# A two-group streaming encoder layer on one core: value differences by tile, two pool products earlier, one-pass operands for the turns

## The chip, the cores and the metric

The kernel runs on one core of one Trainium2 chip. The metric is the device time of one execution in microseconds, median of the runs.

## What is computed

One layer for two request groups with shared weights: 1024 new rows of a prompt and 64 rows of a running sample with 512 cached K/V rows, 1024 channels, all in float32. In short:

```python
hn = norm(x) * (1 + sc1) + sh1            # sc1, sh1, ... from c @ w_mod + b_mod
u, q, k, v = split(hn @ w_in)             # 512 columns each
pool_out = pool_mixer(u, hist)            # windows 2, 4, 8, 16; 4 groups of 128 channels; @ w_pool, * scale
z = q @ k.T / 8                           # 8 heads of 64, strictly causal
a = sigmoid(z) * prod over later keys j < t of (1 - sigmoid(z_tj))
attn = a @ v
x = layer_norm(ALPHA * x + (1 + g1) * concat(pool_out, attn) @ w_out)
ff = moe(norm(x) * (1 + sc2) + sh2)       # top group of 4, then top 2 of its 4 experts, silu gates, width 256
y = layer_norm(ALPHA * x + (1 + g2) * ff)
```

The outputs are y, k and v of both groups and the last 15 pool rows. The weights a are differences of the running product S of the stay probabilities, so that a @ v can be had as S @ (differences of v along the rows) plus the last value row; the kernel does it in this way.

## The kernel before, in words

Channels lie on partitions and rows on columns in the room `proj` [128, 16, 1088] (0-3 pool, 4-7 q, 8-11 k, 12-15 v, called `vT`). It works in three blocks.

`block_a` (line 177) loads x by tiles of 128 rows (nine tiles, the last of 64 rows is the sample), normalises a tile on ScalarE or VectorE, turns it with eight TensorE transposes (`turn`, line 462, instructions at 469) into two PSUM banks, which ScalarE copies; scales and shifts it, splits it into two float32r parts, and multiplies by w_in in three products a step (`product`, line 478). Beside it the modulation vectors are computed. `plus`, an identity in float32r, is made from `ident` by ScalarE after the fifth of sixteen column blocks (line 652). The turns are of two kinds: with float32 operands and `ident`, and with float32r operands and `plus`.

`block_b` (line 904) does the attention in 56 units; a unit is a tile of query rows, a pair of heads, and up to 512 keys. Units 0 to 7 are the sample (64 new keys, then 512 cached ones, for four pairs), 8 to 11 tile 0 (128 columns), 12 to 15 tile 1 (256), 16 to 19 tile 2 (384), 20 to 23 tile 3 (512), from 24 on two units a pair. Every engine goes through a loop over u with its part: TensorE does scores(u) (line 1211), turn(u-2) of the weights (flip, line 1152), steps written out in the table `PE_BESIDE`, and values(u-3) (line 1253); ScalarE does the sigmoid of u (line 1387 or 1385), copies turn(u-2) and does the steps of `ACT_BESIDE`; VectorE does the scan of u (running product, lines 1532 to 1544), copy_att(u-3) (line 1552) and the steps of `DVE_BESIDE`. Waits on semaphores join them; within an engine the order is that of the tables. The steps that matter here:
- `TV:n` turns the value differences of tile ORDER[n] (ORDER is 8, 0, 1, ..., 7) on TensorE and copies them on ScalarE; `turn_dv` (line 1191) waits for `dv_ready`.
- `DV:0` on VectorE at u = 3 makes the differences of all 1024 prompt columns in one instruction (line 1508, called at 1653) and copies the edge column (line 1654); those of the sample's 64 columns are made at the block's start (lines 1518, 1519).
- `PM:n`, n from 0 to 11, is a product of the pool mixer (line 1189): four groups by pieces of 512, 512 and 64 columns.
- `wh:k` and `wl:k` split w_out into two parts (ScalarE line 1421, VectorE line 1558); w_out is loaded by SyncE (line 1054) once the value rows are stored.
- `M0:n`, `M1:n` and the others from unit 28 on are the output product and what follows it.

`block_c` (line 1678) turns K for output (`turn_k`, line 2377, instructions at 2381, 32 of them), makes the routing tables (VectorE from line 1938, TensorE lines 2404 to 2421), gathers rows by expert and runs a loop over 24 tiles of 128 rows: up product (line 2496), silu on ScalarE and GpSimd, two transposes of `actv` (`turn_act`, line 2470, instructions at 2475), split, down product (line 2525). Rows of x are turned in the loop with float32r operands already (line 2442).

Of the kernel before, what the change touches and what calls it, by code (L numbers as in the profile page):

```python
# [23 lines left out]
P = 128  # L24
D = 1024
# [98 lines left out]
def build(nc, x_prompt, x_sample, c_prompt, c_sample, cache_k, cache_v, state_pool,  # L124
# [11 lines left out]
    with ExitStack() as outer:  # L136
# [21 lines left out]
        with ExitStack() as mid:  # L158
# [7 lines left out]
            block_a(nc, ident, plus, mhalf, psum, proj, utail, exs, mod_d, x_prompt, x_sample, c_prompt,  # L166
# [6 lines left out]
        block_c(nc, over, we_rooms, ident, plus, mhalf, psum, proj, old_room, wgr, blog, blog_last, gather, rs_hn2, last_hn2, last_shift,  # L173
# [3 lines left out]
def block_a(nc, ident, plus, mhalf, psum, proj, utail, exs, mod_d, x_prompt, x_sample, c_prompt, c_sample,  # L177
            w_mod, b_mod, w_in, state_pool, stage, cache_k, wp, psc, wgr, blog, vprev,
            w_pool, pool_scale, w_group, w_router, b_group, b_router, cache_v):
    with ExitStack() as ctx:  # L180
# [33 lines left out]
        xp = arena[:, 0:PT * D].rearrange("p (t d) -> p t d", d=D)  # L214
        xT = arena[:, PT * D:PT * D + KC * NT].rearrange("p (k c) -> p k c", c=NT)
# [207 lines left out]
        def _(pe):  # L423
# [38 lines left out]
            def turn(t):  # L462
                r, banks = rows(t), turn_banks(t)
                pe.wait_ge(*normed(t))
                if t >= 2:
                    pe.wait_ge(xT_copied, t if t >= 6 else t - 1)
                src = xp[:, t, :] if t < PT else stage[:, 0, :]
                for k in range(KC):
                    mm = pe.transpose(banks[:, k // 4, (k % 4) * P:(k % 4) * P + r],
                                      src[0:r, k * P:(k + 1) * P], ident[0:r, 0:r])  # L470
                mm.then_inc(xT_done, 1)
# [98 lines left out]
        def _(act):  # L570

            act.wait_ge(const_ready, MODB)
# [74 lines left out]
            for m in range(FC):  # L647
# [3 lines left out]
                if m == 4:  # L651
                    act.activation(plus[:, :], ident[:, :], ACT.Copy)
# [178 lines left out]
def packed(unit):  # L831
# [72 lines left out]
def block_b(nc, over, we_raw, w_up, w_down, ident, plus, mhalf, psum, proj, proj_bits, utail, logits, fixed, mod_d, x1_d, hn2_d, ff_d, x_prompt, x_sample,  # L904
# [4 lines left out]
    with ExitStack() as ctx:  # L909
# [19 lines left out]
        edge, shift_cols = rooms(nc, ctx, ("edge", [P, 4, 2], F32), ("shift_cols", [P, KC], F32))  # L929
# [217 lines left out]
        def _(pe):  # L1147
# [43 lines left out]
            def turn_dv(n):  # L1191
                j = ORDER[n]
                r = rows(j)
                pe.wait_ge(dv_ready, 2 if n else 1)
# [297 lines left out]
        def _(dve):  # L1492
# [13 lines left out]
            def differences(lo, hi):  # L1506

                then(dve.tensor_tensor(vT[:, :, lo + 1:hi][:, :, ::-1], vT[:, :, lo:hi - 1][:, :, ::-1],
                                       vT[:, :, lo + 1:hi][:, :, ::-1], ALU.subtract))

# [5 lines left out]
            then(dve.tensor_tensor(edge[:, :, 1], vprev[:, :], vT[:, :, SEQ], ALU.subtract))  # L1516
            stage_v(0)
            differences(SEQ, NT)
            dve.tensor_copy(vT[:, :, SEQ], edge[:, :, 1]).then_inc(dv_ready, 1)
# [118 lines left out]
            for u in range(nu + LAG + 1):  # L1638
# [12 lines left out]
                for step, n in beside(DVE_BESIDE, u):  # L1651
                    if step == "DV":
                        differences(0, SEQ)
                        dve.tensor_copy(vT[:, :, 0], edge[:, :, 0]).then_inc(dv_ready, 1)
# [23 lines left out]
def block_c(nc, over, we_rooms, ident, plus, mhalf, psum, proj, old_room, wgr, blog, blog_last, gather, rs_hn2, last_hn2, last_shift,  # L1678
# [981 lines left out]
```

## Time and profile before

| | us |
|---|---|
| median of 3 runs | 828.92 (824.43 to 832.34) |
| the profiled execution | 828.35 |
| its span | 826.6 |
| TensorE busy | 786.3 |
| VectorE busy | 570.4 |
| ScalarE busy | 369.9 |

Times in the rows count from the start of the span. PE is TensorE's matmul side and PEld its weight loads; DVE is VectorE, ACT ScalarE, POOL GpSimd. A busy share counts an instruction from start to end, so pipelined matmuls can fill it with less than full work. PEclk is the granted clock of TensorE as a share of 2.4 GHz, in the page in tenths (9 is full, 5 is 1.2 GHz).

### The profile page before, as it was taken

Reading aid. Unit: us, or ns where it says so; the run is one execution under the profiler, and the core shown is the slowest. Engines: PE = TensorE matmul, PEld = TensorE weight load, DVE = VectorE, ACT = ScalarE, POOL = GpSimd, SP = SyncE. Lnnn points to the kernel's source line nnn. Section 1 sums busy time; section 2 is a strip of 40 time slices with the busy share of each in tenths; the row PEclk is TensorE's granted clock in tenths of the full one; section 3 lists DMA queues with packets and bytes.
Section 4 is the critical chain, followed back from the end, with each engine's and each line's share of the span. In section 5 each row is a group of like instructions: output and inputs, shape, how many; then the busy total and the mean of one; then the engine's idle time right before and its main releaser. Section 6 shows DMA issues by size and latency. Waiting matters only on the chain. (4 is left out here: it accounts for less than half of the span.)

```text
span 826.6 us, 13533 instructions
## 1 busy us (share of the span) xinstructions
PE 786.3 (95%) x4844; PEld 618.8 (75%) x4845; DVE 570.4 (69%) x653; ACT 369.9 (45%) x679; POOL 310.6 (38%) x261
## 2 busy tenths in 40 slices
PE   7999999999989999998999998699999999999995
PEld 4889999999956555775676787488888888888641
DVE  6769876741064794886768867979556999655178
ACT  4661221221254963444436435654454444444254
POOL 2100899960010030210000020348566788564256
PEclk9999999999995899999999998799999999999997
DMA  9957555630065540421202137967878998889695
GB/s 315 384 169 256 172 174 165 183 101 3 1 212 206 130 138 7 124 76 52 77 26 77 58 122 274 325 234 239 311 272 305 414 409 275 287 295 362 247 379 197
DMA packets 78707, 166.39 MB, mean 201 GB/s; under 512 B 7445, under 2 KB 32581, under 8 KB 76610
## 3 DMA queue, kind: packets, MB, share of 16 engines
q1 hardware_dynamic: 69418, 132.14, 46.1%
q0 software_dynamic: 8048, 29.36, 9.9%
q10 hardware_dynamic: 1192, 4.21, 1.5%
q8 instruction: 33, 0.54, 0.3%
q14 instruction: 16, 0.13, 0.0%
HBM read 132.57 MB, written 33.12 MB: 200 GB/s over the span
## 5 line engine op out<-in xcount | busy, mean ns | idle before, releaser
L2496 PE MATMUL psum<-we_hi,x_parts 128*128 x384 | 138.2, 405 | 0.8 <-ACT x_parts L2253 0.8
L2041 DVE TENSOR_TENSOR we_lo<-we_raw,we_hi 128x2048 fp32r<-128x2048 f32 x48 | 116.9, 2440 | 2.2 <-ACT we_hi L2221 0.7
L484 PE MATMUL psum<-hn_hi,w_hi 128*128 128x364 f32 (+1 forms) x380 | 91.3, 332 | 1.2 <-DVE hn_lo L710 1.1
L484 PE MATMUL psum<-hn_lo,w_hi 128*128 128x364 f32 (+1 forms) x380 | 90.3, 329 | 0.0
L484 PE MATMUL psum<-hn_hi,w_lo 128*128 128x364 f32 (+1 forms) x380 | 90.0, 328 | 0.0
L2040 DVE CAST we_hi<-we_raw 128x2048 fp32r<-128x2048 f32 x44 | 60.4, 1372 | 40.4 <-DMA we_raw<-in_w_up_dram 21.0
L2496 PEld LDWEIGHTS psum<-we_hi,x_parts 128*128 128x128 f32 x384 | 72.7, 189 | 15.6 <-issue 1.1
L1265 PE MATMUL psum<-wo_hi,mixin 128*128 128x512 f32 (+1 forms) x256 | 82.9, 395 | 1.3 <-DVE logits L1636 0.9
L2496 PE MATMUL psum<-we_lo,x_parts 128*128 x192 | 75.8, 395 | 0.0
L787 DVE SCALAR_TENSOR_TENSOR proj<-wm,cT,proj 128x2048 f32<-128x2048 f32 x28 | 73.7, 2679 | 1.5 <-DMA wm<-in_w_mod_dram 1.5
L484 PEld LDWEIGHTS psum<-hn_hi,w_hi 128*128 128x128 f32 x380 | 66.6, 189 | 5.0 <-issue 3.2
L645 ACT ACTIVATE w_hi<-w_raw 128x1024 fp32r<-128x1024 f32 x14 | 14.9, 1062 | 117.9 <-PE psum L484 117.9
L484 PEld LDWEIGHTS psum<-hn_hi,w_lo 128*128 128x128 f32 x380 | 67.0, 189 | 0.0
L484 PEld LDWEIGHTS psum<-hn_lo,w_hi 128*128 128x128 f32 x380 | 66.9, 189 | 0.0
L1138 POOL TENSOR_TENSOR rs_x<-var_x,mhalf 128x1 f32<-128x1 f32 (+1 forms) x9 | 12.0, 1334 | 137.9 <-DVE var_x L1594 137.9
L1542 DVE TENSOR_TENSOR_SCAN ring<-ring,mask 128x128 f32<-128x128 f32 (+3 forms) x64 | 49.1, 808 | 13.9 <-ACT ring L1387 13.9
L1152 PEld LDWEIGHTS psum<-plus,ring_bits 128*128 128x128 f32 (+1 forms) x332 | 32.5, 143 | 33.0 <-issue 28.6
L1387 ACT ACTIVATE ring<-psum 128x1024 f32<-128x1024 f32 (+3 forms) x48 | 39.0, 813 | 38.5 <-PE psum L1211 38.2
L1265 PEld LDWEIGHTS psum<-wo_hi,mixin 128*128 128x128 f32 (+1 forms) x256 | 46.3, 181 | 13.2 <-issue 1.7
L1211 PE MATMUL psum<-proj 64*128 64x512 f32 (+4 forms) x208 | 49.7, 555 | 0.7 <-ACT k_room L1367 0.7
L1265 PE MATMUL psum<-wo_lo,mixin 128*128 128x512 f32 (+1 forms) x128 | 49.9, 390 | 0.0
L677 DVE TENSOR_TENSOR w_lo<-w_raw,w_hi 128x1024 fp32r<-128x1024 f32 x16 | 22.0, 1375 | 40.2 <-ACT w_hi L645 40.1
(380 smaller groups left out, 1598.1 us busy)
## 6 DMA issues: line engine op xcount, KB each, us to landing
we_raw<-in_w_up_dram SPq DMA_DIRECT2D x32, 1024.0 KB, 6.5
wm<-in_w_mod_dram SPq DMA_DIRECT2D x16, 1024.0 KB, 5.5
we_raw<-in_w_down_dram SPq DMA_DIRECT2D x16, 1024.0 KB
w_raw<-in_w_in_dram SPq DMA_DIRECT2D x16, 512.0 KB, 6.4
we_raw<-ff_d SPq DMA_DIRECT2D x12, 512.0 KB, 7.3
proj<-in_x_prompt_dram SPq DMA_DIRECT2D x4, 1024.0 KB, 8.0
sc_room<-in_w_mod_dram SPq DMA_DIRECT2D x4, 1024.0 KB, 11.2
wo_raw<-in_w_out_dram SPq DMA_DIRECT2D x2, 2048.0 KB, 11.3
```

The source lines that it names most:

```text
L484: mm = pe.matmul(psum[:, 2 * c + slot, 0:n], w[:, slot, k, :], hn[:, k, t0:t0 + n], start=(k == 0 and w is w_hi and hn is hn_hi), stop=(k ...
L645: act.activation(w_hi[:, slot, :, :], w_raw[:, slot, :, :], ACT.Copy).then_inc(w_hi_ready, 1)
L677: dve.tensor_tensor(w_lo[:, slot, :, :], w_raw[:, slot, :, :], w_hi[:, slot, :, :].bitcast(F32), ALU.subtract).then_inc(w_split, 1)
L787: ins = dve.scalar_tensor_tensor(out=out, in0=w, scalar=c, in1=out, op0=ALU.mult, op1=ALU.add)
L1152: return pe.transpose(out.bitcast(F32R), bits, plus[0:r, 0:r])
L1211: mm = pe.matmul(out, qT, k, start=True, stop=True)
L1265: mm = pe.matmul(out[0:r, :], mix_room(n)[:, part, k, 0:r], w[:, k, 512 * half:512 * half + 512], start=(k == 0 and part == 0 and w is wo_ ...
L1387: act.activation(ring[0:r, u % RING, :, 0:n], psum[0:r, 2 * s:2 * s + 2, 0:n], ACT.Sigmoid, scale=-0.125).then_inc(stay_ready, 1)
L1542: ins = dve.tensor_tensor_scan(w, w, mask[0:r, end - n:end][:, ::-1], first, ALU.mult, ALU.max)
L2040: then(dve.tensor_copy(we_hi[:, a:b], raw))
L2041: dve.tensor_tensor(we_lo[:, a:b], raw, we_hi[:, a:b].bitcast(F32), ALU.subtract).then_inc(ready, 1)
L2496: mm = pe.matmul(psum[:, bank, :], x[:, s, k, :], w[:, bass.ds(at + k * 2 * DE, 2 * DE)], start=(k == 0 and x is x_hi and w is we_hi), sto ...
```

## The change

The differences are made tile by tile, `DV:n` for each of the eight prompt tiles, two units before the `TV:n` that uses them; the edge columns of all tiles are saved first, and `turn_dv` waits for the differences of its own tile. `PM:2` and `PM:3` go from units 17 and 18 to 6 and 8 and the later ones close up by about one place. The turns of x in `block_a`, of K and of `actv` in `block_c` take float32r operands (the same bits); `plus` is made at the start of ScalarE's part.

```diff
 # block_a
-                src = xp[:, t, :] if t < PT else stage[:, 0, :]
+                src = xp_bits[:, t, :] if t < PT else stage_bits[:, 0, :]
                 for k in range(KC):
-                    mm = pe.transpose(banks[:, k // 4, (k % 4) * P:(k % 4) * P + r],
-                                      src[0:r, k * P:(k + 1) * P], ident[0:r, 0:r])
+                    mm = pe.transpose(banks[:, k // 4, (k % 4) * P:(k % 4) * P + r].bitcast(F32R),
+                                      src[0:r, k * P:(k + 1) * P], plus[0:r, 0:r])
...
+            act.wait_ge(const_ready, IDENT)
+            act.activation(plus[:, :], ident[:, :], ACT.Copy)
             act.wait_ge(const_ready, MODB)
...
-                if m == 4:
-                    act.activation(plus[:, :], ident[:, :], ACT.Copy)
 # tables of block_b
 PE_BESIDE = {
-    1: "TV:0", 3: "PM:0", 4: "PM:1", 5: "TV:1", 7: "TV:2", 9: "TV:3", 10: "TV:4", 12: "TV:5", 14: "TV:6", 15: "TV:7",
-    16: "TV:8", 17: "PM:2", 18: "PM:3", 19: "PM:4", 20: "PM:5", 21: "PM:6", 22: "PM:7", 23: "PM:8", 24: "PM:9",
-    25: "PM:10", 26: "PM:11", 28: "M0:0", 29: "M1:0", 31: "M0:1", 33: "M1:1", 34: "T0:0", 35: "M0:2", 36: "T1:0",
+    1: "TV:0", 3: "PM:0", 4: "PM:1", 5: "TV:1", 6: "PM:2", 7: "TV:2", 8: "PM:3", 9: "TV:3", 10: "TV:4", 12: "TV:5", 14: "TV:6", 15: "TV:7",
+    16: "TV:8", 17: "PM:4", 19: "PM:5", 20: "PM:6", 21: "PM:7", 22: "PM:8", 23: "PM:9",
+    24: "PM:10", 26: "PM:11", 28: "M0:0", 29: "M1:0", 31: "M0:1", 33: "M1:1", 34: "T0:0", 35: "M0:2", 36: "T1:0",
...
 DVE_BESIDE = {
-    3: "DV:0", 16: "wl:0", 17: "wl:1", 18: "wl:2", 19: "wl:3", ...
+    3: "DV:1", 5: "DV:2", 7: "DV:3", 8: "DV:4", 10: "DV:5", 12: "DV:6", 13: "DV:7", 14: "DV:8", 16: "wl:0", 17: "wl:1", ...
...
 # block_b (ACT_BESIDE follows PE_BESIDE)
-        edge, shift_cols = rooms(nc, ctx, ("edge", [P, 4, 2], F32), ("shift_cols", [P, KC], F32))
+        edge, shift_cols = rooms(nc, ctx, ("edge", [P, 4, TILES], F32), ("shift_cols", [P, KC], F32))
...
-                pe.wait_ge(dv_ready, 2 if n else 1)
+                pe.wait_ge(dv_ready, n + 1)
...
-            def differences(lo, hi):
-
+            def differences(n):
+
+                j = ORDER[n]
+                lo, hi = j * P, j * P + rows(j)
                 then(dve.tensor_tensor(vT[:, :, lo + 1:hi][:, :, ::-1], vT[:, :, lo:hi - 1][:, :, ::-1],
                                        vT[:, :, lo + 1:hi][:, :, ::-1], ALU.subtract))
+                dve.tensor_copy(vT[:, :, lo], edge[:, :, j]).then_inc(dv_ready, 1)
...
-            then(dve.tensor_tensor(edge[:, :, 1], vprev[:, :], vT[:, :, SEQ], ALU.subtract))
+            dve.tensor_tensor(edge[:, :, PT], vprev[:, :], vT[:, :, SEQ], ALU.subtract)
+            by_tile = vT[:, :, 0:SEQ].rearrange("p f (i c) -> p f i c", c=P)
+            then(dve.tensor_tensor(edge[:, :, 1:PT], by_tile[:, :, 0:PT - 1, P - 1], by_tile[:, :, 1:PT, 0], ALU.subtract))
             stage_v(0)
-            differences(SEQ, NT)
-            dve.tensor_copy(vT[:, :, SEQ], edge[:, :, 1]).then_inc(dv_ready, 1)
+            differences(0)
...
                     if step == "DV":
-                        differences(0, SEQ)
-                        dve.tensor_copy(vT[:, :, 0], edge[:, :, 0]).then_inc(dv_ready, 1)
+                        differences(n)
 # block_c
-                    mm = pe.transpose(psum[0:rows(t), K_BANKS[t], f * P:(f + 1) * P], proj[:, 8 + f, t * P:t * P + rows(t)], ident[:, :])
+                    mm = pe.transpose(psum[0:rows(t), K_BANKS[t], f * P:(f + 1) * P].bitcast(F32R),
+                                      proj_bits[:, 8 + f, t * P:t * P + rows(t)], plus[:, :])
...
-                    mm = pe.matmul(psum[:, 3, k * P:(k + 1) * P], actv[:, k * P:(k + 1) * P], ident[:, :],
+                    mm = pe.matmul(psum[:, 3, k * P:(k + 1) * P].bitcast(F32R), actv_bits[:, k * P:(k + 1) * P], plus[:, :],
                                    start=(k == 0), stop=(k == 1), is_transpose=True, skip_group_check=True)
```

## Rows read from the trace of the kernel before

**Rows 1.** The page: busy time by engine, and TensorE's clock in 40 slices

```profile
PE 786.3 (95%) x4844; PEld 618.8 (75%) x4845; DVE 570.4 (69%) x653; ACT 369.9 (45%) x679; POOL 310.6 (38%) x261
...
PEclk9999999999995899999999998799999999999997
```

**Rows 2.** Windows: length, busy time by engine (count), granted clock, DMA share, GB/s

```profile
247.20:249.40 2.20, 0.04 (x2) 0.02 (x1) 2.17 (x3) 0.70 (x2) 0.00 (x0) 1.00 0.35 135
249.50:276.80 27.30, 27.30 (x182) 17.81 (x182) 13.24 (x29) 16.58 (x37) 0.00 (x0) 0.50 0.40 155
276.80:300.00 23.20, 22.33 (x168) 12.62 (x166) 22.02 (x27) 19.40 (x34) 7.76 (x13) 1.00 0.75 196
...
600.00:700.00 100.00, 100.00 (x500) 81.66 (x499) 83.68 (x46) 48.23 (x92) 73.88 (x41) 1.00 0.91 338
...
22.00:60.00 38.00, 36.96 (x314) 32.36 (x315) 24.98 (x51) 24.96 (x48) 2.56 (x2) 1.00 0.76 269
```

**Rows 3.** Timeline of VectorE: start, duration, instruction, idle before and releaser

```profile
234.07 0.40 DVE L1508 TENSOR_TENSOR proj<-proj 128x252 f32<-128x252 f32 x1
...
244.73 4.39 DVE L1508 TENSOR_TENSOR proj<-proj 128x4092 f32<-128x4092 f32 x1
249.16 0.17 DVE L1654 COPY proj<-edge 128x4 f32<-128x4 f32 x1
249.23 0.28 DVE L1532 TENSOR_TENSOR_SCAN ring<-ring,mask_two 128x64 f32<-128x64 f32 x1
...
249.62 1.28 DVE L1534 TENSOR_TENSOR_SCAN ring<-ring 128x512 f32<-128x512 f32 x1
...
277.98 1.81 DVE L1542 TENSOR_TENSOR_SCAN ring<-ring,mask 128x384 f32<-128x384 f32 x2 [1.97 <-ACT ring L1387]
```

**Rows 4.** Timelines of ScalarE and TensorE around the wait for the differences

```profile
246.81 0.60 ACT L1385 ACTIVATE ring<-psum 128x512 f32<-128x512 f32 x1 [0.94 <-PE psum L1211]
...
249.38 0.68 PE L1152 MATMUL psum<-plus,proj_bits 128*128 128x128 f32 x4 [2.16 <-DVE proj L1654]
```

**Rows 5.** VectorE's groups, 242 to 278 us: count, busy us, mean ns, idle before

```profile
L1542 DVE TENSOR_TENSOR_SCAN ring<-ring,mask 128x256 f32<-128x256 f32 x8 | 5.1, 679 | 4.8 <-ACT ring L1387 4.8
...
L1542 DVE TENSOR_TENSOR_SCAN ring<-ring,mask 128x128 f32<-128x128 f32 x8 | 3.0, 412 | 4.1 <-ACT ring L1387 4.1
...
L1552 DVE TENSOR_SCALAR proj<-psum,vlast 128x128 f32<-128x128 f32 x5 | 1.7, 335 | 0.3 <-PE psum L1253 0.3
```

**Rows 6.** DMA issues: the load of w_out, size each, us to landing

```profile
wo_raw<-in_w_out_dram SPq DMA_DIRECT2D x2, 2048.0 KB, 11.3
```

**Rows 7.** Timeline of TensorE at units 25 and 26

```profile
304.97 1.13 PE L1211 MATMUL psum<-proj 64*128 64x512 f32 x4
...
306.74 1.09 PE L1189 MATMUL psum<-proj,wp 128*128 128x512 f32 x2
307.76 1.09 PE L1253 MATMUL psum<-aT_room,dv 128*64 128x128 f32 x16
308.79 0.49 PE L1211 MATMUL psum<-proj 64*128 64x128 f32 x4
```

**Rows 8.** Timeline of TensorE: turns with ident (two passes) and plus (one)

```profile
235.34 1.21 PE L1152 MATMUL psum<-plus,proj_bits 128*128 128x128 f32 x12
...
20.54 1.04 PE L469 MATMUL psum<-ident,proj 128*128 128x128 f32 x8
...
541.00 0.80 PE L2442 MATMUL psum<-plus,xg 128*128 128x128 f32 x8
...
254.35 0.71 PE L1152 MATMUL psum<-plus,proj_bits 128*128 128x128 f32 x4
...
513.73 6.34 PE L2381 MATMUL psum<-ident,proj 128*128 128x128 f32 x32
```

**Rows 9.** Timeline: the counts' operand on VectorE and the first counting product

```profile
519.04 0.31 DVE L1978 TENSOR_TENSOR both<-e 128x144 bf16<-128x144 f32 x1
...
519.91 0.25 PE L2404 MATMUL psum<-both,ones 128*128 128x16 bf16 x4
```

More of the change, by code:

```diff
@@ L165, in build @@
             vprev = mid.enter_context(nc.sbuf_tensor("vprev", [P, 4], F32))
-            block_a(nc, ident, plus, mhalf, psum, proj, utail, exs, mod_d, x_prompt, x_sample, c_prompt,
+            block_a(nc, ident, plus, mhalf, psum, proj, proj_bits, old_bits, utail, exs, mod_d, x_prompt, x_sample, c_prompt,
                     c_sample, w_mod, b_mod, w_in, state_pool, old_room, cache_k, wp, psc, wgr, blog, vprev,
@@ L172, in build, with block_a @@
                 v_prompt, pool_prompt, v_sample, pool_sample)
-        block_c(nc, over, we_rooms, ident, plus, mhalf, psum, proj, old_room, wgr, blog, blog_last, gather, rs_hn2, last_hn2, last_shift,
+        block_c(nc, over, we_rooms, ident, plus, mhalf, psum, proj, proj_bits, old_room, wgr, blog, blog_last, gather, rs_hn2, last_hn2, last_shift,
                 logits, fixed, mod_d, x1_d, hn2_d, ff_d, w_up, w_down, ln2_g, ln2_b, k_prompt, k_sample, y_prompt, y_sample)
-def block_a(nc, ident, plus, mhalf, psum, proj, utail, exs, mod_d, x_prompt, x_sample, c_prompt, c_sample,
+def block_a(nc, ident, plus, mhalf, psum, proj, proj_bits, stage_bits, utail, exs, mod_d, x_prompt, x_sample, c_prompt, c_sample,
             w_mod, b_mod, w_in, state_pool, stage, cache_k, wp, psc, wgr, blog, vprev,
@@ L214, in block_a @@
         xp = arena[:, 0:PT * D].rearrange("p (t d) -> p t d", d=D)
+        xp_bits = proj_bits[:, :, :].rearrange("p a b -> p (a b)")[:, 0:PT * D].rearrange("p (t d) -> p t d", d=D)
         xT = arena[:, PT * D:PT * D + KC * NT].rearrange("p (k c) -> p k c", c=NT)
@@ L1675, in block_b, with block_c @@
         return hn2_of(TILES - 1), by_chunk(sh2)
-def block_c(nc, over, we_rooms, ident, plus, mhalf, psum, proj, old_room, wgr, blog, blog_last, gather, rs_hn2, last_hn2, last_shift,
+def block_c(nc, over, we_rooms, ident, plus, mhalf, psum, proj, proj_bits, old_room, wgr, blog, blog_last, gather, rs_hn2, last_hn2, last_shift,
             logits, fixed, mod_d, x1_d, hn2_d, ff_d, w_up, w_down, ln2_g, ln2_b, k_prompt, k_sample, y_prompt, y_sample):
@@ L1714, in block_c @@
         sg = sb("sg", [P, DE])
-        actv = sb("actv", [P, DE])
+        actv_bits, actv = one_room(nc, ctx, [P, DE], ("actv_bits", F32R), ("actv", F32))
         at_hi = sb("at_hi", [P, 2, P], F32R)
```

6 rows, old and new, of tables (ACT_BESIDE, DVE_BESIDE) are left out of this document.

## The prediction

> **What bounds the kernel now.** I read the page first: TensorE is busy for 95% of the span, in nearly every slice, so TensorE or its clock is where time can be had [rows 1]. The clock line shows full speed (9) everywhere but in slices 12 and 13, around 24 and in the last. The windows cut that out: from 249.50 to 276.80 us TensorE is busy without a gap, but at a granted clock of 0.50, which is its lower level of 1.2 GHz; from 276.80 on it has 1.00 (2.4 GHz) again [rows 2]. What it did just before the fall stands in the row before: in 247.20 to 249.40 it was busy for 0.04 of 2.20 us. The timeline of VectorE says why: one difference over 4092 columns a partition, 4.39 us, then an edge copy of 0.17 us, and the TensorE row that starts at 249.38 waited 2.16 us for that copy [rows 3, 4]. So one coarse VectorE instruction costs a stall of 2.2 us and, as I read it, brings on 27.3 us at half clock. At half clock TensorE paces this stretch; VectorE is busy for 13.24 of 27.30 us. In the next window, at full clock, VectorE is the pace: 22.02 of 23.20 us.
>
> **The change, part by part.** The sum is made against the profiled execution: it took 828.35 us, with a span of 826.6, beside a median of 828.92 over three runs.
>
> Value differences by tile. Removed: 4.39 + 0.17 us on VectorE at unit 3. Added: eight pairs of a difference over 508 columns and an edge copy. From 252 columns at 0.40 us and 4092 at 4.39 us [rows 3] a column costs 3.99/3840 = 1.04 ns, so 508 take 0.40 + 0.27 = 0.67 us; with the copy's 0.17 and a hand-over of 0.03 us a tile costs 0.87 us, eight of them 7.0. VectorE gains 2.4 us of work, but spread over units 3 to 14, and the turn of tile n at unit u waits only for the piece made at VectorE's unit u-2. The scan that the turn of weights at unit u also needs is of u-2 as well, so the new wait is at most 0.87 us less that turn.
>
> What the stall's going is worth is what comes due next. I take as likeliest that the clock stays at full, and then VectorE is the bound from unit 5 to the scan of unit 16. That scan starts at 277.98 now [rows 3]. After the change the scan of unit 5 can start when its sigmoid is done, 246.81 + 0.60 = 247.4 [rows 4]. From there VectorE has: scans of units 5, 6, 7 at 1.28, 0.28, 1.28 [rows 3]; of 8 to 11, two of 128 columns each, 0.74 a unit (0.41 each less their overlap), 2.96; of 12 to 15, two of 256, 1.27 a unit, 5.08 [rows 5]: together 10.9. Eight copies of attention at up to 0.33: 2.6 [rows 5]. Seven tiles' differences: 6.1. The sum is 19.6 us; with the share of idle time of the window in which VectorE is the pace now (1.18 of 23.20, rows 2) 20.6. One more delay: w_out is loaded from 249.0 and takes 11.3 us to land [rows 6], so until about 260.5; ScalarE's first cast of it stands at unit 12, which by the same sum comes before that (VectorE's part up to unit 10 ends near 257.5), and holds up the sigmoid of unit 13. A cast of about 1 us after the landing and the sigmoid bring that to 262, VectorE wants it at 261 by the sum: I take 0.9 us. So unit 16 is scanned at 247.4 + 20.6 + 0.9 = 268.9, 9.1 us earlier. TensorE would not be in the way: its 27.3 us at half clock are 13.7 at full, plus 1.5 for the two products drawn forward. From unit 16 on VectorE has the same work in the same order, so the 9.1 us are kept. Bounds for this part: if VectorE's small pieces cost nothing, 13; if the clock falls as before, the stall of 2.2 us less what the products cost there (below): -1.
>
> Two pool products drawn forward. Products 2 and 3 go to units 6 and 8, the others close up, unit 18 and unit 25 lose theirs. At units 17 to 24 VectorE is the pace and a product more or less changes nothing. At unit 25 TensorE is: scores at 304.97, the product at 306.74, the next scores at 308.79, without an idle time [rows 7]. Its product of 512 columns takes 1.0 us from start to the next start (306.74 to 307.76). VectorE's chain there gives part of it back, I take 0.8 (bounds 0 and 1.0). At half clock the two drawn forward would cost twice 1.5, 3.0 us, on TensorE.
>
> One-pass operands. I call the float32 form with `ident` two-pass and the float32r form with `plus` one-pass. Eight two-pass turns take 1.04 us, the first seven at (1.04 - 0.27)/7 = 110 ns; eight one-pass ones 0.80 us, (0.80 - 0.25)/7 = 79 ns, and a string of twelve (1.21 - 0.25)/11 = 87 ns (0.27 and 0.25 are what one takes). The gain is 23 to 31 ns each at full clock, and I take 26; at half clock one-pass turns come at (0.71 - 0.33)/3 = 127 ns against (6.34 - 0.42)/31 = 191 ns [rows 8]. The page "TensorE: Matmul & The Clock Gate" of the Trainium skill (section "LDWEIGHTS (loading the stationary operand)") says that a weight load costs its columns at 1.2 GHz, about 107 ns for 128, whatever the rest; a turn loads 128 columns, so by that rule the one-pass form would save next to nothing, and this part would be 0. The 79 to 87 ns of these rows are below the rule's figure, so the trace differs and I go by the trace.
> - In the first block there are 72 turns. The first 32 wait for normalised rows and hide; 8 of the fifth tile stand ahead of a short chain, and 24 of tiles 6 to 8 in a stream that keeps TensorE busy for 36.96 of 38.00 us [rows 2]: 32 x 26 ns = 0.8 us (bounds 0 and 1.9). The copy of the identity moves to ScalarE's start, 0.3 us where ScalarE has nothing due until the first rows are normalised.
> - 32 turns of K: 6.34 us now. The counts are ready at 519.04 + 0.31 = 519.35 and TensorE's first counting product starts at 519.91, behind the turns [rows 8, 9]: 0.4 us to gain (bounds 0 and 0.5), since ScalarE's copies then pace the turns and VectorE's chain sets the rest.
> - 24 expert tiles with two turns each, in the loop where TensorE is busy for 100.00 of 100.00 us [rows 2]: 48 x 26 ns = 1.25 us (bounds 0 and 1.8).
>
> Sum: 9.1 + 0.8 + 0.8 + 0.4 + 1.2 = 12.3 us. 828.35 - 12.3 = 816.0; the median lies 0.6 above the profiled execution, so the forecast is 828.92 - 12.3 = 816.6 us.
>
> **The rivals.** A, the forecast: the clock holds. For it: the stretch of 2.2 us without work just before the fall goes, and up to there the clock had held from the start [rows 1, 2]. Against: TensorE has less to do than VectorE in units 5 to 15, 15.2 of some 21.5 us, and the turns that fill it get shorter.
> B: the clock falls in this stage all the same, for all or part of the stretch. Then the 2.2 us of stall are gained and the products at units 6 and 8 cost 3.0; with the other terms (0.8 + 0.8 + 0.4 + 1.2) that is 2.4 us: 826.5. A fall for half as long lies midway, at 821.
> C, slower: the clock falls later, in the low load up to unit 15, and is still low when the wide units come. In units 16 to 23 TensorE has about 3.3 us of work a unit by the durations of unit 25 [rows 7] with fewer columns, VectorE paces at about 3.6; at half clock TensorE needs 6.6, 3 us more a unit. It eats the 12.3 us when more than four of these eight units run at half clock; if all do, the cost is 24 us and the time 828.9 - 12.3 + 24 = 840.6. For it: the low clock stayed for 27.3 us although TensorE was busy all the time [rows 2]. Against: it rose at 276.8, just when units of 384 columns began.
> D: the transfer of w_out holds the stage. It lands at 260.5 whatever is done here; if the clock holds and VectorE is faster than I think, unit 12 waits for it up to 3 us. It caps the gain: 10 us instead of 12.3, 818.9. This lies inside A's range.
> E: the turns save nothing, the stage does as in A: 816.6 + 2.4 = 819. The weight-load rule of "TensorE: Matmul & The Clock Gate" in the Trainium skill, named above, leads here.
>
> **How the numbers follow.** A with D and E as its shades: 0.68, from 811 to 821. B: 0.24, 820 to 827.5. C: 0.05. Something else that leaves it where it is: 0.03. A measurement of this kernel can tell about 1%, 8.3 us, from no change. Faster by more, below 820.6: nearly all of A and a little of B, 0.65. Within 1%: 0.30. Slower by over 1%: C, 0.05. The range from 811 (VectorE's pieces cheaper, bounds of the turns) to 827 (B in full) leaves out the top of B, C, and a little below.
>
> **What would show it.** In the profile after: no wait of TensorE for the value differences above 1 us; a granted clock of 1.00 through what is 249 to 277 now; VectorE busy for over 90% from unit 5 to 15; scan of the first 384-column unit near 269; eight differences of about 0.67 us each; 8 turns in the first block at under 90 ns a start; the counting product starting within 0.1 us of its operand. Wrong would be the prediction if the clock is at 0.50 for over 10 us there, or if the first 384-column scan starts after 274.

## The result: 0.5% faster, 3.5 us where 12.3 were forecast

| kernel | median us | range | runs |
|---|---|---|---|
| before | 825.64 | 821.51 to 835.85 | 20 |
| changed | 822.17 | 816.91 to 824.29 | 20 |

The ratio is 0.995, with a 95% interval of 0.9929 to 0.9972. This and the later ratios leave out executions more than 1.5% above the fastest of their kernel, and the slowest of before are among those; the medians and counts in this text are over all. The profiled execution of the changed kernel took 822.00 us with a span of 820.3, so profile against profile the change is worth 6.35 us; what stands out is that the upper end of the times went from 835.85 to 824.29. Seven of the twenty executions of before lie above 831 and none of the changed kernel, so the mean falls by more than the median: from 827.67 to 821.94, 5.7 us.

The forecast was 816.6 us. It was built on a median of before of 828.92 over three runs; that of the twenty is 825.64. The gain is 8.8 us short (3.5 for 12.3) and the base was 3.3 us too high, which together leave 822.17 some 5.5 us above 816.6. That 822.17 lies in the stated range of 811 to 827 says nothing for the mechanism: the range reaches to 827 to take in rival B, in which the clock falls all the same.

The page after, TensorE's clock in 40 slices:

```profile
PEclk9999999999999999999999996699999999999997
```

Against [rows 1] slices 12 and 13 are full now, and 24 and 25 are lower. The windows of the attention stage (length, busy time of PE, PEld, DVE, ACT, POOL, granted clock, DMA share, GB/s), and VectorE's groups from 243 to 271 us:

```profile
247.80:269.40 21.60, 20.15 (x205) 13.45 (x205) 17.54 (x41) 17.68 (x44) 0.00 (x0) 1.00 0.54 208
269.40:290.00 20.60, 18.40 (x139) 10.03 (x137) 20.59 (x25) 16.69 (x30) 7.39 (x13) 1.00 0.80 217
```

```profile
L1511 DVE TENSOR_TENSOR proj<-proj 128x508 f32<-128x508 f32 x8 | 5.4, 672 | 0.0
...
L1513 DVE COPY proj<-edge 128x4 f32<-128x4 f32 x8 | 1.4, 172 | 0.3
```

A piece of 508 columns takes 0.672 us, where I had worked out 0.67, and its edge copy 0.172. The clock is at 1.00 all the way, where [rows 2] had 0.50. VectorE is busy for 17.54 of 21.60 us, 81% and not over 90%. The first scan of 384 columns:

```profile
269.41 1.81 DVE L1547 TENSOR_TENSOR_SCAN ring<-ring,mask 128x384 f32<-128x384 f32 x2 [0.97 <-ACT ring L1388]
```

It stands at 269.41 against 277.98 in [rows 3]; the forecast was 268.9. The stage itself takes 25.28 us from the scan of unit 3 to this one, where the forecast had 268.9 - 243.53 = 25.4; the rest is a late start (below). So in this pair of profiles the stage takes the time that was forecast. The start does not. TensorE's timeline at the start:

```profile
17.64 3.57 PE L437 MATMUL psum<-sc_room,cT 128*32 128x128 f32 x64 [0.93 <-DMA sc_room<-in_w_mod_dram]
21.15 0.88 PE L470 MATMUL psum<-plus,proj_bits 128*128 128x128 f32 x8
21.86 0.30 PE L476 MATMUL psum<-ident,modrow 128*128 128x128 f32 x1
...
23.79 0.41 PE L485 MATMUL psum<-hn_hi,w_hi 128*128 128x364 f32 x1 [0.99 <-DVE hn_lo L711]
```

The eight one-pass turns take 0.88 us as against 1.04 in [rows 8], but the 64 scale products before them take 3.57 us: the clock was at half from 17.6 to 21.0 us. The block ends 0.6 us later than before instead of 0.8 us earlier. The counting products, VectorE's operand and TensorE's start, against [rows 9]:

```profile
512.76 0.31 DVE L1982 TENSOR_TENSOR both<-e 128x144 bf16<-128x144 f32 x1
```

```profile
513.13 0.41 PE L2409 MATMUL psum<-both,ones 128*128 128x16 bf16 x9 [1.48 <-DVE both L1982]
```

They follow after 0.37 us instead of 0.87: TensorE now waits for VectorE, not for its own turns.

### The profile page after: what moved, and what is told of

Read it like the earlier page. It is cut to its first block and busy times, and to the rows that moved or that the text cites. A ratio compares the mean times of both kernels' runs of the same rounds, so it can differ in the third digit from the quotient of the medians.

```text
span 820.3 us, 13548 instructions
## 1 busy us (share of the span) xinstructions
PE 777.8 (95%) x4844; PEld 613.5 (75%) x4845; DVE 574.8 (70%) x668; ACT 368.1 (45%) x679; POOL 307.8 (38%) x261
## 5 line engine op out<-in xcount | busy, mean ns | idle before, releaser
L2045 DVE TENSOR_TENSOR we_lo<-we_raw,we_hi 128x2048 fp32r<-128x2048 f32 x48 | 118.8, 2478 | 1.5
L1153 PEld LDWEIGHTS psum<-plus,ring_bits 128*128 128x128 f32 (+1 forms) x332 | 31.6, 140 | 30.7 <-issue 25.4
L678 DVE TENSOR_TENSOR w_lo<-w_raw,w_hi 128x1024 fp32r<-128x1024 f32 x16 | 25.2, 1573 | 40.6 <-ACT w_hi L648 40.6
L2144 POOL DMA_INDIRECT ff_d<-yst,idsy x22 | 46.5, 2112 | 8.5 <-issue 6.3
```

What stands on the lines that cost most here:

```text
L1153: return pe.transpose(out.bitcast(F32R), bits, plus[0:r, 0:r])
L2045: dve.tensor_tensor(we_lo[:, a:b], raw, we_hi[:, a:b].bitcast(F32), ALU.subtract).then_inc(ready, 1)
L2144: pool.indirect_dma_start(ff_d, bass.IndirectOffsetOnAxis(idsy[:, s:s + 1], 0), yst[:, s, :], None).then_inc(scattered[s], 16)
```

## The experiments

Two measures are used throughout. The first is the way from the start of the scan of unit 3 to that of unit 16 (the first of 384 columns), from VectorE's timeline:

| profile | large difference or tiles | clock at half near 240 | at 249 | unit 3 to 5 | unit 3 to 16 |
|---|---|---|---|---|---|
| before | large | no | yes | 6.10 | 34.45 |
| late_turns_only | large | no | yes | 6.10 | 34.15 |
| longer_stall | larger | no | yes | 7.36 | 35.44 |
| before_again | large | yes | no | 6.10 | 25.75 |
| turns_in_a_only | large | yes | no | 6.10 | 25.73 |
| turns_a_again | large | yes | no | 6.10 | 25.75 |
| fill_short | large, wait filled | no | no | 6.10 | 25.67 |
| fill_stall | large, wait overfilled | yes | no | 6.10 | 29.00 |
| changed | tiles | no | no | 3.91 | 25.28 |
| after_third | tiles | no | no | 3.92 | 25.29 |
| changed_timed | tiles | no | no | 3.91 | 25.30 |
| no_turns_in_a | tiles | no | no | 3.92 | 25.31 |
| after_again | tiles | yes | no | 5.37 | 26.74 |
| tiles_only | tiles, products as before | no | no | 3.92 | 23.65 |
| no_products_moved | tiles, products as before | no | no | 3.91 | 23.64 |
| no_products_again | tiles, products as before | yes | no | 5.49 | 25.23 |

The second is the mean granted clock of each execution, which is recorded for all of them. The three profiled executions of the table with a fall at 249 have 0.957 to 0.965, the others 0.969 to 0.983. So a mean of 0.965 or less is taken here as the sign of the long fall; it is a sign read from these profiles, and does not show the stretch itself.

**The kernel before, once more, unchanged.**

> The kernel before, unchanged. Theory 1: its executions come in two kinds; most have the clock at full from 249 us on, with 25.7 us from the scan of unit 3 to that of unit 16, and end at 822 to 828; about a fifth have it at half there, with 34.4 us, and end above 831. The profile shows one of the two. Rival: the fall is in every execution and the groups of times come from another place.

Median 826.08 (822.46 to 834.92, 12 runs). Its profile is of the kind without the fall at 249:

```profile
240.00:244.00 4.00, 4.00 (x18) 1.88 (x19) 3.82 (x4) 1.90 (x5) 0.00 (x0) 0.57 0.70 238
```

```profile
248.10 0.53 PE L1152 MATMUL psum<-plus,ring_bits 128*128 128x128 f32 x4
249.41 0.54 PE L1152 MATMUL psum<-plus,proj_bits 128*128 128x128 f32 x4 [0.78 <-DVE proj L1654]
```

```profile
269.30 1.81 DVE L1542 TENSOR_TENSOR_SCAN ring<-ring,mask 128x384 f32<-128x384 f32 x2 [1.17 <-ACT ring L1387]
```

The wait ends at the same time as in [rows 4], since VectorE sets it, but it is 0.78 us long and not 2.16. A short fall at 240.4 to 243.8 had made TensorE late; the wait took that up for nothing, and the clock did not fall at 249. The 384-column scan is at 269.30, within 0.2 us of the changed kernel's. In the six profiles with the large difference and no filling the two falls exclude each other, three to three; none of them has neither, so 25.7 us is always the time with the short fall, except in fill_short below. The executions with a mean clock of 0.965 or less are 5 of 35, 4 of 26, 3 of 23, 4 of 30 and 4 of 12 of before in the five sets, 20 of 126 or one in six, and 31 of 162 with the three variants of before that keep the large difference and its wait. Of the 77 executions in the six timed runs with the tiles (lows_on_gpsimd aside) none has one; their lowest is 0.969. (The clock of the twenty executions of before in the result above is not recorded; seven of them lie above 831, as against 16 of these 126.)

**The tiles alone.**

```diff
-    3: "DV:0", 16: "wl:0", ...
+    3: "DV:1", 5: "DV:2", 7: "DV:3", 8: "DV:4", 10: "DV:5", 12: "DV:6", 13: "DV:7", 14: "DV:8", 16: "wl:0", ...
```

(with the waits and the edge columns of the change; tables of products and all turns as before; `plus` is still made at ScalarE's start)

> The kernel before with the value differences tile by tile as the only change (no product moved, all turns as before). Theory 1: the stall at the large difference lets TensorE's clock fall in a part of the executions of before (those at 831 to 836 us), at a cost of about 8.5 us each; where it does not fall the tiles bring nothing, since unit 12 waits for w_out anyway. Then this kernel has no execution above 829, a median of 822.5 to 824.5, and the lowest times of before and of this one are alike; scan of the first 384-column unit near 268.8, first product at 22.3. Rival: the stall of 2.2 us itself is what is saved, in every execution; then the whole set of times lies 2 us or more below that of before, upper ones too.

Median 821.74 (817.00 to 823.31, 12 runs) beside 825.44 for before (35 runs), ratio 0.9955 (0.9935 to 0.9976). One part of three gives as much as the whole change. No execution lies above 829 and none has a mean clock below 0.975. The forecast of 268.8 for the scan was too late: it came at 267.31, and from unit 3 to 16 in 23.65 us, where an execution of before with the clock held has 25.7. So the tiles do bring 2.1 us without any fall, which neither theory had in this form. Theory 1 missed here: the median is 0.8 us below its range, and the lowest time is 817.00 against 822.25 of before. The sign that the rival named is there: the whole set of times lies lower by 2 us and more. Units 3 to 5 take 3.93 us instead of 6.10, which is those 2.1 us; where the clock held, what held unit 5 up was VectorE's own 4.6 us on the large difference, and not TensorE's wait of 0.78.

**The wait filled, the difference left large.** Ahead of TensorE's wait, on the bank that the turn will write:

```diff
                 out = take("TV", n, (dv_copied, n + 1))
+                if n == 1:
+                    for _ in range(5):
+                        pe.matmul(out[:, :], ident[:, :], ident[:, None, :].broadcast_to([P, 4, P]), start=True, stop=True)
+                pe.wait_ge(dv_ready, 2 if n else 1)
```

> The kernel before with five products of 512 columns on a bank nobody reads, placed in front of TensorE's wait for the large difference; the stall of VectorE's 4.39 us stays as it is, nothing is left out of the result. Theory 1: the clock stays at full through the stage, no execution above 829, median 823 to 825, first 384-column scan at 266 to 269. Rival (the wait itself costs, the clock is beside it): scan of the 384-column unit at 275 or later, times as before or above, 825 to 836.

Median 825.36 (822.93 to 830.28), ratio 0.9991 (0.9964 to 1.0019): both the median and the highest time are above what theory 1 had. The clock did not fall at 249, but this profile has the short fall at 240.5, with which it did not fall without filling either; five products outlasted the wait and pushed unit 6 out by 3.2 us: 29.0 us from unit 3 to 16. So this run does not decide. (In both edits the `take` of the bank moves ahead of the wait.) The same with two (`range(2)`):

> The kernel before with two (not five) extra products of 512 columns in front of TensorE's wait for the large difference, so that they end before the wait does. Theory 1: the clock holds, the stall stays, and the way from the scan of unit 3 to that of unit 16 is 25.7 us, as in the execution of the kernel with one-pass turns in the first block where the clock held; no execution above 831, median 823.5 to 825. Rival: two products are too little to hold the clock, and a fifth of the executions are above 831 as before.

Median 826.38 (822.54 to 829.76, 12 runs), ratio 0.9993 (0.9961 to 1.0025); 1.4 us above the range of theory 1, with no execution above 831 as it said.

```profile
247.20:249.40 2.20, 1.82 (x5) 0.51 (x4) 2.17 (x3) 0.71 (x2) 0.00 (x0) 1.00 0.35 132
249.50:269.00 19.50, 18.64 (x200) 13.00 (x202) 12.92 (x29) 15.86 (x39) 0.00 (x0) 1.00 0.57 217
```

```profile
247.07 1.95 PE L1197 MATMUL psum<-ident 128*128 128x512 f32 x4
249.43 0.54 PE L1152 MATMUL psum<-plus,proj_bits 128*128 128x128 f32 x4 [0.41 <-DVE proj L1657]
```

TensorE meets the wait at the time of [rows 2, 4], with no fall near 240, VectorE is as late as there, and with 1.82 us of the window filled the clock stays at 1.00: 25.67 us instead of 34.45. This is the cleanest pair, one profile each: with the idle time the clock fell, with it filled the clock held, and the half clock costs 34.45 - 25.67 = 8.8 us, the wait itself next to nothing of that. In the 24 executions of the two filled kernels no mean clock is at 0.965 or below (the lowest is 0.967); at one in six that would come about by chance in 0.84 to the 24th power, 1.5% of such sets. The median did not fall with it, since most executions of before don't have this fall.

**A longer wait.**

```diff
                     if step == "DV":
+                        then(dve.tensor_copy(vT[:, :, 0:SEQ // 2], vT[:, :, 0:SEQ // 2]))
                         differences(0, SEQ)
```

> The kernel before with a copy of half of the value columns onto themselves (2048 a partition, some 1 to 2.2 us) ahead of the large difference, so that TensorE's wait grows from 2.2 to 3.3 to 4.5 us. Theory 1: the clock falls at 249 in most or all executions (mean clock at 0.965 or below instead of in one of six), and the median rises by the added wait and some 8 us of half clock, to 832 to 838. Rival (the fall is chance, unrelated to the length of the wait): the median rises by 1 to 2 us and a sixth of the executions have the low mean clock.

```profile
250.98 0.75 PE L1152 MATMUL psum<-plus,proj_bits 128*128 128x128 f32 x4 [3.42 <-DVE proj L1655]
```

Median 828.51 (825.16 to 837.24, 12 runs) beside 826.67 in this job (30 runs). The wait is 3.42 us and the profiled execution has the fall, but only 2 of 12 have a mean clock of 0.965 or below. Here theory 1 fell: it had the fall in most or all executions, and the median rose by 1.8 us, as the rival said. So the length of the wait, in the order of these runs, does not decide alone. What TensorE did before it may: in the table no profile has both falls. But no experiment altered what TensorE does before 240 us, so that is not shown.

**The turns of the first block taken back.**

```diff
-                src = xp_bits[:, t, :] if t < PT else stage_bits[:, 0, :]
+                src = xp[:, t, :] if t < PT else stage[:, 0, :]
...
-                                      src[0:r, k * P:(k + 1) * P], plus[0:r, 0:r])
+                                      src[0:r, k * P:(k + 1) * P], ident[0:r, 0:r])
```

> The changed kernel with the turns of x in the first block back on float32 operands; all the rest of the change stays. Theory 1: the one-pass turns thin out TensorE's work just ahead of the first scale product, its clock falls from 17.6 to 21.0 us, and the first product comes at 23.8 instead of 22.3. With the old turns the clock holds there, the first product comes at 22.0 to 22.4, the first block ends at 229.5 to 230.8, and the median is 1 to 1.5 us below the changed kernel: 820.5 to 821.5. Rival: the fall there is chance and the shorter turns are a gain of 0.8 us; then this kernel is 0.8 us slower than the changed one, 823.

Median 822.10 (818.62 to 824.57, 12 runs): equal to the changed kernel's, 0.6 us above the range of theory 1 and 0.9 below the rival. First product at 22.54, last at 229.46, each within 0.2 us of what was expected. The turns alone, on the kernel before:

> The kernel before with the one-pass turns in the first block as the only change. Theory 1: clock at half for one piece between 14 and 21 us, first product at 23.5 to 24, last product 0.6 us later than before, median 0.3 to 1 us above before, and the upper group of times (831 to 836) still there. Rival: 0.8 us faster than before.

Median 828.52 (816.68 to 835.30, 12 runs), ratio 0.9987 (0.9940 to 1.0033): unclear, with 4 of 12 executions at a mean clock of 0.963 or below. Its profile has no fall at the start:

```profile
17.56 1.95 PE L437 MATMUL psum<-sc_room,cT 128*32 128x128 f32 x64 [0.98 <-DMA sc_room<-in_w_mod_dram]
...
22.16 0.40 PE L485 MATMUL psum<-hn_hi,w_hi 128*128 128x364 f32 x1 [0.99 <-DVE hn_lo L711]
```

And the last product is at 229.46 as in two of the profiles of before's turns (229.46 and 229.48). So where the clock holds, the 32 turns that I had put into a full stream save 0.05 us of the block instead of 32 times 26 ns. Over all profiles in which it holds, the last product is at 229.28 to 229.56 with the new turns (four) and at 229.46 to 229.86 with the old ones (eleven), 0.2 us on the mean. Three more profiles for the fall at the start:

> The changed kernel, unchanged, one more profile. Theory 1: from unit 3 to unit 16 again 25.3 us; the first product at 23.8 if the clock falls at 17.6 again, at 22.1 to 22.3 if that fall is not in every execution.

> The changed kernel, a third profile, for the fall of the clock at 17.6 us alone. If the fall at the start comes from the one-pass turns but not in every execution, it shows in about one of three; if the first was chance in a thousand, never again. First product at 23.8 or at 22.2.

> The kernel before with the one-pass turns in the first block alone, a second profile for the same question: first product at 23.8 with the fall or 22.2 without; from unit 3 to unit 16 either 25.7 us or 34.4 us.

The single times are 823.03, 820.89 and 824.89. after_third has the fall at 17.8, the other two have not. With changed_timed below it was there in 2 of 6 profiles with the one-pass turns in the first block and in none of the 11 with the old ones. That the turns cause it fits, but two of six against none of eleven does not settle it: two falls put at random among seventeen profiles would both be among these six in 15 of 136 cases.

**The products back at their places** (the tables of before, the first block's turns of before; tiles, turns of K and of expert rows as in the change):

> The changed kernel with the turns of x in the first block on float32 operands and the pool products back at their old units; differences by tile and the one-pass turns of K and of the expert rows stay. It differs from the run without the turns of x by the products alone. Theory 1: the two products drawn forward are on TensorE's path at units 6 and 8 and lengthen the way from the scan of unit 3 to that of unit 16 from 23.65 us to 25.3, and nothing comes back at units 17 to 25, where VectorE is the pace; so here that way takes 23.65 us, the times are 1.6 us below that run's (822.1): 820.5, and 0.6 to 1 us below those of tiles alone. Rival, as I forecast: the products pay back 0.8 us at unit 25 and this kernel is 0.8 us slower than that run.

Median 820.62 (818.26 to 823.07, 9 runs), ratio to before 0.9947 (0.9928 to 0.9967). From unit 3 to 16 it differs from the runs with the moved products by 25.29 - 23.64 = 1.65 us, and these are not paid back: from unit 16 to 24 both take 26.93 us, from 24 to 28 both 10.84. TensorE's timeline of the changed kernel shows the two on the path:

```profile
249.04 0.43 PE L1190 MATMUL psum<-proj,wp 128*128 128x64 f32 x2 [0.18 <-ACT dv L1417]
249.41 0.69 PE L1254 MATMUL psum<-aT_room,dv_old 128*64 128x64 f32 x16
250.02 1.07 PE L1212 MATMUL psum<-k_room,proj 64*64 64x512 f32 x4
...
252.78 1.12 PE L1190 MATMUL psum<-proj,wp 128*128 128x512 f32 x2
253.84 0.69 PE L1254 MATMUL psum<-aT_room,dv_old 128*64 128x64 f32 x16
254.45 0.49 PE L1212 MATMUL psum<-proj 64*128 64x128 f32 x4
```

The product stands ahead of values(u-3), and that ahead of the next scores, for which ScalarE and then VectorE wait. Without them:

```profile
248.31 0.22 PE L1153 MATMUL psum<-plus,ring_bits 128*64 128x128 f32 x1
248.46 0.69 PE L1254 MATMUL psum<-aT_room,dv_old 128*64 128x64 f32 x16
249.07 1.07 PE L1212 MATMUL psum<-k_room,proj 64*64 64x512 f32 x4
```

Then both versions side by side on one chip:

> The changed kernel beside the version without moved products and without the first block's one-pass turns. Theory 1: 822, with no execution at a mean clock of 0.965 or below. Rival: equal to the other version within 0.5 us.

> The same version as no_products_moved. Theory 1: 1.6 us below the changed kernel by the moved products, and up to 0.6 more where the clock falls at the start: 820 to 820.6. Rival: as the changed kernel.

822.65 (818.41 to 824.75, 12 runs) and 820.66 (818.27 to 824.81, 12 runs), before 826.67 (30 runs); ratios to before 0.9942 (0.9913 to 0.9972) and 0.9944 (0.9925 to 0.9963). The medians put the version without the moved products 2.0 us ahead, the ratios to before do not separate the two. The stage times of the profiles do, by 1.65 us where the clock held in both.

**The late turns alone** (K and expert rows, on the kernel before):

```diff
-                    mm = pe.matmul(psum[:, 3, k * P:(k + 1) * P], actv[:, k * P:(k + 1) * P], ident[:, :],
+                    mm = pe.matmul(psum[:, 3, k * P:(k + 1) * P].bitcast(F32R), actv_bits[:, k * P:(k + 1) * P], plus[:, :],
```

> The kernel before with the one-pass turns of K and of the expert rows as the only change. Theory 1: the expert tiles come every 9.80 us instead of 9.83 (0.6 to 0.75 us over 24 tiles), the counting product follows its operand in 0.37 us instead of 0.76 where the clock is low, and the times are 0.6 to 1.2 us below those of before with the same two groups, some above 831. Rival: 1.6 us, as I forecast for the two terms.

Median 822.07 (816.11 to 828.85, 12 runs) beside 825.86 (23 runs), ratio 0.9953 (0.9916 to 0.9991), with 5 of 12 executions at a mean clock of 0.961 or below. From the turn of expert tile 4 to that of tile 20 it needs 156.3 us, 9.77 a tile; the two profiles of before 9.83; the changed kernel's four lie between 9.80 and 9.81. That is 0.03 to 0.06 us a tile. Over all profiles the tiles come every 9.84 us with the old turns (eight) and every 9.80 us with the new ones (nine), on the mean 0.041 us a tile, 1.0 us over 24. The counting product follows its operand after 0.37 us, but so it does in before_again, where the clock had come back in the middle of the turns: that term exists only in some executions (0.87 to 1.01 us in four of the eight profiles with the old turns, 0.62 in one, 0.37 in three). The turns of K bring more behind it: from the operand of the counts (`both`) to the first turn of gathered rows (line 2442 in before) it is 14.1 to 15.5 us in the eight profiles with the old turns and 13.5 to 14.1 in the nine with the new, 14.75 and 13.87 on the mean. So the two kinds of turn are worth 1.9 us together, and the median fell by 3.8. It is not the long fall that hides the rest: the seven executions without its sign lie at 819.6 on the mean against 825.4 of before's, the five with it at 828.3 against 833.3. The rest is open.

**The low parts of w_out on GpSimd.** On no_products_moved; a try for more, since VectorE is the pace from unit 16 to 24:

```diff
+            for k in range(KC):
+                pool.wait_ge(wo_hi_ready, k + 1)
+                pool.tensor_tensor(wo_lo[:, k, :], wo_raw[:, k, :], wo_hi[:, k, :].bitcast(F32), ALU.subtract).then_inc(wo_split, 1)
```

(and the `wl` steps out of VectorE's table)

> The version without the moved products and without the first block's one-pass turns, and with the eight subtractions that give the low part of w_out on GpSimd instead of VectorE. VectorE is the pace from unit 16 to 24 at 3.09 and 3.62 us a unit, of which 1.21 us is this subtraction; GpSimd took 1.9 to 2.6 us for one of that size in the first block and is idle here. Theory 1: the units come at 2.6 to 3.1 us, ScalarE or TensorE being the next pace, unit 16 to unit 24 takes 22 to 24 us instead of 26.9, and 3 to 4 us come off: 817. Rival: GpSimd and VectorE slow one another while both run, VectorE's scans grow by as much as it is relieved of, and the time is that of the version without (820.6) or more.

Median 829.75 (825.74 to 831.86), ratio to before 1.0049 (1.0024 to 1.0074): slower than before, and 9 us above no_products_moved (820.62) on which it is built. GpSimd's and VectorE's groups from 255 to 300, and a window:

```profile
L1110 POOL TENSOR_TENSOR wo_lo<-wo_raw,wo_hi 128x1024 fp32r<-128x1024 f32 x8 | 20.0, 2511 | 36.6 <-ACT wo_hi L1425 36.6
```

```profile
L1550 DVE TENSOR_TENSOR_SCAN ring<-ring,mask 128x256 f32<-128x256 f32 x8 | 9.3, 1202 | 0.4 <-ACT ring L1391 0.4
...
L1514 DVE TENSOR_TENSOR proj<-proj 128x508 f32<-128x508 f32 x4 | 4.6, 1138 | 0.0
...
L1516 DVE COPY proj<-edge 128x4 f32<-128x4 f32 x4 | 2.7, 682 | 0.1
```

```profile
263.20:283.70 20.50, 16.27 (x74) 9.04 (x74) 16.93 (x20) 12.00 (x21) 12.05 (x5) 0.50 0.42 116
```

The 256-column scans go from 677 to 1202 ns, the differences from 672 to 1138, the edge copies from 172 to 682, on the mean. But these means mix two values. GpSimd's first three subtractions run from 259.99 to 267.96, its fourth from 271.17; VectorE's timeline:

```profile
260.31 2.21 DVE L1516 COPY proj<-edge 128x4 f32<-128x4 f32 x1
262.44 3.37 DVE L1550 TENSOR_TENSOR_SCAN ring<-ring,mask 128x256 f32<-128x256 f32 x2
...
265.98 2.52 DVE L1514 TENSOR_TENSOR proj<-proj 128x508 f32<-128x508 f32 x1
268.54 0.17 DVE L1516 COPY proj<-edge 128x4 f32<-128x4 f32 x1
268.61 1.27 DVE L1550 TENSOR_TENSOR_SCAN ring<-ring,mask 128x256 f32<-128x256 f32 x2
```

VectorE is not slowed evenly: single instructions last 1.8 to 2.1 us longer, nearly the length of one subtraction on GpSimd, and the next of the same kind takes its usual time once GpSimd has paused at 267.96. Its copy out of PSUM at 265.74 took 0.32 us, as ever, while GpSimd worked. VectorE is late by that, TensorE then waits, and the clock falls at 263.2 to 283.7. The rival is borne out, and the fall came on top.

## Why the prediction was wrong

- **The step that failed** is "What the stall's going is worth", which took the stall and, as I read it, the 27.3 us at half clock as belonging to the kernel. By the mean clocks they belong to about one execution in six (20 of 126; in the twenty of the result, by their times, rather one in three), and the profiled one was of these. Nothing in its time gave that away: at 828.35 it lay near the median of the three runs, because it had none of the short falls near 380 and 430 us that other profiles have (before_again and fill_short both; it takes 123.25 us from unit 32 to 55, they take 127.4). A rare long fall and the missing frequent short ones had summed to an ordinary time.
- **The mechanism was right where the fall occurs.** Filling the wait shows it; 34.45 us become 25.3 with the change, 9.2 where 9.1 were forecast. In the executions of before with the clock held it is 25.7 to 25.3, 0.45 us: the tiles bring 2.1 and the moved products take 1.65 of it back. And where there is a short fall near 240 the changed kernel is even 1.0 us behind (26.74 against 25.75), because the large difference's wait used to take that up. At one in six, 9.2 us are 1.5 on the mean and little on the median.
- **The stage's sum** came out to 0.1 us (25.4 forecast from unit 3 to 16, 25.28 measured; 269.41 against 268.9 is the late start), and that is luck: its errors cancel. w_out held nothing up, where 0.9 us had been put in: with 11.3 us to landing for two loads I let the first land with the second, but ScalarE's first cast was at 258.79 in tiles_only. And TensorE was on the path from unit 5 to 9, which I had excluded by comparing sums of work over eleven units; without the moved products it is 23.64 us from unit 3 to 16 and the scan comes at 267.3, so VectorE's part was put 1.7 us too high.
- **The products drawn forward** were forecast at +0.8 us gained and lost 1.65. Wrong were both halves: VectorE is not the pace in units 6 to 9, and from unit 24 to 28 nothing is left of TensorE's free microsecond (10.84 us with and without), where a fifth had been taken off.
- **The turns of the first block**: 0.8 forecast, 0.05 to 0.2 with the clock held and -0.6 in the profile of the changed kernel. A busy share near full (36.96 of 38.00 us) does not say that the path runs there: between 22 and 60 us TensorE's waits for `hn_lo` of VectorE grew from 1.1 to 1.6 us with the shorter turns (turns_in_a_only), so part of what they save is waited away.
- **The turns of K**: 0.4 forecast as the time to the first counting product; that is 0.5 to 0.6 where the clock is low there and 0 in others. Up to the first turn of gathered rows they bring 0.9 us on the mean, which was not in the sum.
- **The expert rows**: 1.25 forecast, 1.0 by the means of the profiles, 41 ns a tile of the 52 worked out. The weight-load rule of "TensorE: Matmul & The Clock Gate" (LDWEIGHTS) in the Trainium skill, by which nothing would be gained, is not borne out: the eight turns of the first block take 0.88 us against 1.04 of the old ones, (0.88 - 0.25)/7 = 90 ns a turn.
- **Rival B** had a gain of 2.4 us, which is near the 3.5 measured, for another reason: the clock does not fall in the changed kernel, it mostly does not fall in the kernel before. The value of the case where the clock holds in both I had not worked out, and that was the step missing among the rivals.

For the change itself the parts come near the whole. Without the seven executions above 831 the median of before is 824.43, 2.3 us above the changed kernel's; 0.45 for the stage, 0.9 for the turns of K and 1.0 for the expert rows are 2.3 to 2.4. This is an estimate from means of profiles, and the late start in 2 of 4 profiles of the changed kernel (0.6 us) is not in it.

What stays open: why late_turns_only and tiles_only gain some 2 us more than their stages show, what makes the long fall come in one execution and not in the next, and what decides between the short falls near 240, 380, 430 and 780 us and none. These are not free either: from unit 32 to 55 it is 123.3 us without one and 127.4 with both, and the 780 us fall comes with 1.7 us more from the last expert turn to the end (56.5 to 56.7 against 54.8 to 55.0).

## What to carry to other kernels

Before a stretch at the low clock is put on the bill, profile the unchanged kernel more than once, or look at the mean clock of every run: one profile shows one outcome, and a time near the median is no sign that it is the usual one. Work out what a removed stall is worth for an execution in which nothing falls; here that was 2.1 us of some 11 for the tiles, and 0.45 of 9.2 with the products drawn forward. And follow a step that is drawn forward through the order of its engine to the next thing somebody waits for; comparing an engine's sum over a long stretch hides that it is late in the first third of it.

## What was not expected of the hardware

The clock fell after TensorE had been idle for 2.16 us, and stayed at half for 27.3 us while it was busy for all of that time; with TensorE busy for 1.82 of the 2.20 us before 249.4 it did not fall, and with a wait of 0.78 us after a short earlier fall it did not either. A wait of 3.42 us brought the low mean clock in 2 of 12 executions only. While GpSimd subtracted 1024 columns (2.51 us), VectorE's edge copy of four columns took 2.21 us instead of 0.17, and a pair of 256-column scans 3.37 instead of 1.27: one VectorE instruction at a time was held for about as long as GpSimd's instruction lasted.
